# First six tiles of a two-layer hybrid decoder: MLP input handed over in SBUF, initial loads reordered, HBM-to-HBM weight casts in packets of one row

**Profiler page.** The page is one execution under the profiler, slowest core; times in us unless marked ns, Lnnn a source line. Parts: engine busy times, 40 slices in busy tenths (PEclk is TensorE's granted clock), DMA queues, the critical chain, the costliest instruction groups (busy, mean ns, idle before and its releaser), DMA issues.

```text
span 2762.9 us, 53646 instructions; the slowest of 8 cores (2746.9 to 2762.9 us)
## 1 busy us (share of the span) xinstructions
PE 2462.2 (89%) x16251; PEld 1422.9 (51%) x16251; DVE 1513.3 (55%) x3186; ACT 1385.6 (50%) x3367; POOL 809.2 (29%) x1279
## 2 busy tenths in 40 slices
PE   3748999999999999999899999989898779899898
PEld 1425666655555545555555555545454445555454
DVE  1424555655655576555556555455465445567556
ACT  2635565565666533555455534454456665543312
POOL 2423232233233300433333312322344454320000
PEclk7879999999999999999999999999999899999999
DMA  9956547577666976599569562273235322245622
GB/s 164 154 85 174 175 148 203 146 180 189 149 143 131 228 207 232 135 220 173 138 147 211 165 230 85 77 228 111 79 104 171 108 85 84 61 120 163 201 96 96
DMA packets 179107, 414.18 MB, mean 150 GB/s; under 512 B 73280, under 2 KB 109296, under 8 KB 164592
## 3 DMA queue, kind: packets, MB, share of 16 engines
q1 hardware_dynamic: 159408, 334.44, 36.7%
q0 software_dynamic: 19424, 76.32, 20.0%
HBM read 405.11 MB, written 143.65 MB: 199 GB/s over the span
## 4 chain that ended last, share of the span: by engine, by line
PE 61%; ACT 11%; DMA 10%; issue 7%; DVE 6%; POOL 3%; ACTq 0%; SPq 0%; DVEq 0%; POOLq 0%
PE MB L1205 16%; PE MB L1213 16%; PE FB L977 13%; PE BB L1117 5%; DMA hp<-hst 2%; DMA x<-xacc 1%; DMA w_in_sb<-w_in 1%; DMA wu<-w_ub 1%; ACT uT L1460 1%; POOL ft L1856 1%; PE FB L998 1%; ACT ft L1238 1%; PE FB L1022 1%; ACT ft L1243 1%; ACT ft L1245 1%
## 5 line engine op out<-in xcount | busy, mean ns | idle before, releaser
L1205 PE MATMUL MB<-hTm,wu 128*128 128x384 bf16 (+4 forms) x4608 | 710.9, 299 | 55.7 <-DMA hTm<-hp 38.8
L1213 PE MATMUL MB<-wd,uT 128*128 128x512 bf16 (+1 forms) x2880 | 733.5, 384 | 24.2 <-DVE xacc L1712 11.1
L977 PE MATMUL FB<-w_in_sb,hT 128*128 128x512 bf16 (+1 forms) x2504 | 569.8, 372 | 45.4 <-DMA w_in_sb<-w_in 32.0
L1705 DVE TENSOR_TENSOR uT<-uT 128x384 bf16<-128x384 bf16 (+4 forms) x576 | 259.9, 453 | 622.3 <-ACT uT L1460 619.5
L1712 DVE SCALAR_TENSOR_TENSOR xacc<-MB,r2t,xacc 128x512 f32<-128x512 f32 (+1 forms) x720 | 530.3, 745 | 127.9 <-PE MB L1213 118.7
L1205 PEld LDWEIGHTS MB<-hTm,wu 128*128 128x128 bf16 x4608 | 422.9, 99 | 274.2 <-issue 79.3
L1460 ACT ACTIVATE uT<-MB 128x384 bf16<-128x384 f32 (+4 forms) x576 | 244.4, 426 | 493.2 <-PE MB L1205 490.5
L1213 PEld LDWEIGHTS MB<-wd,uT 128*128 128x128 bf16 (+1 forms) x2880 | 268.9, 100 | 284.8 <-issue 53.5
L977 PEld LDWEIGHTS FB<-w_in_sb,hT 128*128 128x128 bf16 x2504 | 244.0, 100 | 290.4 <-issue 75.1
L1238 ACT ACTIVATE ft<-FB,sstat 128x512 f32<-128x512 f32 x135 | 92.7, 687 | 224.8 <-PE FB L977 224.3
L1117 PE MATMUL BB<-w_o_sb,tq 128*128 128x512 bf16 x720 | 170.3, 380 | 5.5 <-ACT tq L1385 5.3
(11 more groups left out here) (214 smaller groups left out, 3443.4 us busy)
## 6 DMA issues: line engine op xcount, KB each, us to landing
wu<-w_ub SPq DMA_DIRECT2D x136, 512.0 KB, 4.8
wd<-w_db SPq DMA_DIRECT2D x68, 1024.0 KB, 6.4
X<-x SPq DMA_DIRECT2D x53, 512.0 KB, 5.2
xp<-X SPq DMA_DIRECT2D x45, 512.0 KB, 4.8
xacc<-xp SPq DMA_DIRECT2D x43, 512.0 KB, 5.7
w_ub<-w_up POOLq DMA_DIRECT2D x40, 512.0 KB, 11.8
w_db<-w_dn POOLq DMA_DIRECT2D x20, 1024.0 KB, 18.0
x<-xacc SPq DMA_DIRECT2D x32, 512.0 KB, 4.7
```

Of the source, the lines that this page charges most:

```text
L977: ins = e.matmul(FB[fb % 2][:, 0:c1 - c0], lhsT=hT[:, kc, :], rhs=w_in_sb[gi][:, kc, :], start=(kc == 0), stop=(kc == 7))
L1205: ins = e.matmul(MB[m % 3][:, 0:ntok], lhsT=wu[:, kc, f0:f0 + 128], rhs=hTm[:, kc, s['c0']:s['c0'] + ntok], start=(kc == 0), stop=(kc == 7))
L1213: ins = e.matmul(MB[m % 3][0:np_, :], lhsT=uT[s['ui']][:, fc, s['off']:s['off'] + np_], rhs=wd[:, fc, half * 512:(half + 1) * 512], start= ...
L1705: e.tensor_tensor(out=u_, in0=u_, in1=u_, op=ALU.mult).then_inc(usq_done.h, usq_done.up(un))
```

**Starting point.**

- times of 3 runs of the kernel before: 2774.08, 3024.68, 3078.95 us
- the profiled execution: 2764.34 us, span of its slowest core 2762.9 us
- granted TensorE clock, mean of this core: 0.961
- PE busy: 2462.2 us (89%)
- PE busy in the first 300 us: 189.2 us
- DVE, ACT, POOL busy: 55%, 50%, 29%
- DMA: 414.18 MB, mean 150 GB/s

**Reference program.**

```python
D_MODEL, D_FF, DEPTH, WINDOW = 1024, 4096, 2, 128

def trunk(x, k_bufs, v_bufs, states, pos0, n_prefix_valid, attn_norm, w_in, att_sinks,
          lower_bounds, hgrn_out_norm, w_o, mlp_norm, w_up, w_down, final_norm):
    for l in range(DEPTH):
        h = rms_norm(x, attn_norm[l])
        # one projection to 2816 columns; sliding-window attention heads beside a
        # chunked gated linear recurrence; both results concatenated
        mix, nk, nv, ns = mixer(h, k_bufs[l], v_bufs[l], states[l], pos0, n_prefix_valid,
                                w_in[l], att_sinks[l], lower_bounds[l], hgrn_out_norm[l])
        x = x + jnp.einsum('ble,ed->bld', mix, w_o[l])
        h = rms_norm(x, mlp_norm[l])
        u = jnp.square(jax.nn.relu(jnp.einsum('bld,df->blf', h, w_up[l])))
        x = x + jnp.einsum('blf,fd->bld', u, w_down[l])
        ...
    return rms_norm(x, final_norm), ...
```

**Modification.** The first six mixed tiles (g < DIRECT = 6) are marked direct. Their output projection adds X and the PSUM result into xacc[:, g] and not back into X; statistics and transposes read from there; the scaled transposes are written into hTm at slot g. Their stores to xp and hp and the loads back are not issued, and the tile counts as ready LAG_D = 4 steps after its output projection. The second group uses slots 3 to 5. All six loads of w_in are issued in the first step, the waits of the other initial weight loads are moved, the second and third input tiles are loaded after a part of w_in has landed, and the loads of the lower bounds and the final gain (LBL) move from tile 1 to tile 6. Two casts of MLP weights move from tile 1 to tile 0 (PRECAST). The HBM-to-HBM casts are given an access pattern that cannot be merged over neighbouring rows.

```diff
@@ -23,8 +23,10 @@
 NPASS = 8
 WGRP = [(0, 512), (512, 768), (768, 1280), (1280, 1792), (1792, 2304), (2304, 2816)]
 BLOCKED = 'blocked'
-PRECAST = [(kind, k) for k in range(1, 6) for kind in ('P1', 'P5', 'KT')]
+PRECAST = [('KT', 0), ('BG', 0)] + [(kind, k) for k in range(1, 6) for kind in ('P1', 'P5', 'KT')]
 LAG = 9
+DIRECT = 6
+LAG_D = 4
 UPLEAD = 1
 KT_AFTER = 'P5'
 LEAD = 3
@@ -131,6 +133,7 @@
         t['xfree'] = t['k'] - 3 if t['k'] >= 3 else None
         if t['kind'] != 'K':
             t['g'] = g
+            t['direct'] = g < DIRECT
             g += 1
     return tiles
 
@@ -177,8 +180,8 @@
 
     def first(kind, n):
         late = {('P1', 0): ('W0', 0), ('P2', 0): ('W0', 1), ('P3', 0): ('W0', 2), ('P4', 0): ('W0', 3), ('P5', 0): ('W0', 4),
-                ('CUM', 0): ('W0', 5), ('KT', 0): ('W0', 6), ('BG', 0): ('GM', 0), ('P0', 1): ('LBL', 0), ('P4', 1): ('LB', 0),
-                ('BG', 1): ('LB2', 0), ('P0', 2): ('W0', 7)}
+                ('CUM', 0): ('W0', 5), ('KT', 0): ('W0', 6), ('BG', 0): ('GM', 0), ('P0', 6): ('LBL', 0), ('P4', 6): ('LB', 0),
+                ('BG', 6): ('LB2', 0), ('P0', 2): ('W0', 7)}
         if (kind, n) in late:
             what, i = late[(kind, n)]
             add(what, None, n=i)
@@ -240,16 +243,18 @@
             wo_fw[half] = t['k']
             add('OW', t, half=half, bank=(2, 0)[half], u=t['w%d' % half])
             yield 1
-        add('XST', t)
+        if not t['direct']:
+            add('XST', t)
         add('H2S', t)
         yield 1
         t['hm'] = []
         for half in range(2):
             t['hm'].append(use('mb'))
             add('H2T', t, half=half, m=t['hm'][half], prior=h2_last[0])
-        add('H2', t)
-        h2_last[0] = t['k']
-        later_ready.append([LAG, t['g']])
+        if not t['direct']:
+            add('H2', t)
+            h2_last[0] = t['k']
+        later_ready.append([LAG_D if t['direct'] else LAG, t['g']])
 
     def B(t):
         t['bq'], t['bk'] = use('b0'), use('b1')
@@ -568,26 +573,48 @@
             wait_fin.discard(slot)
         later(3, fin)
 
+    base = [grp[0]['g'] if grp[0]['direct'] else 0 for grp in groups]
+
+    def member(gi, slot):
+
+        i = slot - base[gi]
+        return groups[gi][i] if 0 <= i < len(groups[gi]) else None
+
+    def following(gi, slot):
+
+        for gn in range(gi + 1, len(groups)):
+            t = member(gn, slot)
+            if t is not None:
+                return gn, t
+        return None, None
+
     def load_h(gi, slot):
-
-        if gi >= len(groups) or slot >= len(groups[gi]) or (gi, slot) in done_h or groups[gi][slot]['g'] not in ready:
+        t = member(gi, slot)
+        if (gi, slot) in done_h:
             return
         done_h.add((gi, slot))
-        add('PLH', groups[gi][slot], gi=gi, slot=slot, u=up_end[slot])
+        if not t['direct']:
+            add('PLH', t, gi=gi, slot=slot, u=up_end[slot])
 
     def load_x(gi, slot):
-        add('PLD', groups[gi][slot], gi=gi, slot=slot, prior=slot_prev[slot])
+        t = member(gi, slot)
+        if not t['direct']:
+            add('PLD', t, gi=gi, slot=slot, prior=slot_prev[slot])
         wait_pro.discard((gi, slot))
 
+    def next_h(gi, slot):
+        gn, t = following(gi, slot)
+        if gn is not None and t['g'] in ready:
+            load_h(gn, slot)
+
     def try_pro(gi, slot):
-        if gi + 1 >= len(groups) or slot >= len(groups[gi + 1]):
+        gn, t = following(gi, slot)
+        if gn is None or t['g'] not in ready or (gn, slot) in done_pro:
             return
-        if groups[gi + 1][slot]['g'] not in ready:
-            return
-        load_h(gi + 1, slot)
-        done_pro.add((gi + 1, slot))
-        wait_pro.add((gi + 1, slot))
-        later(4, lambda: load_x(gi + 1, slot))
+        load_h(gn, slot)
+        done_pro.add((gn, slot))
+        wait_pro.add((gn, slot))
+        later(4, lambda: load_x(gn, slot))
 
     def load_u(half, prior):
         nq = state['q'] + 1
@@ -598,7 +625,9 @@
         for gi, grp in enumerate(groups):
             n = len(grp)
             nh = (n + 1) // 2
-            chunks = [list(range(0, nh)), list(range(nh, n))]
+            b0 = base[gi]
+            chunks = [list(range(b0, b0 + nh)), list(range(b0 + nh, b0 + n))]
+            spare = [s_ for s_ in range(GS) if member(gi, s_) is None]
             prev = None
             for p_ in range(NPASS + 1):
                 for ci, ch in enumerate(chunks):
@@ -607,7 +636,7 @@
                     ups, downs = [], []
                     if p_ == 0:
                         for slot in ch:
-                            t = grp[slot]
+                            t = member(gi, slot)
                             while t['g'] not in ready:
                                 yield BLOCKED
                             load_h(gi, slot)
@@ -620,19 +649,22 @@
                         while any((gi, slot) in wait_pro for slot in ch):
                             later_q.pop(0)[1]()
                             yield 0.5
-                    ntok = sum(rows(grp[s_]) for s_ in ch)
+                    ntok = sum(rows(member(gi, s_)) for s_ in ch)
                     if p_ < NPASS:
                         q = state['q']
                         ui = use('uT') % 2
                         for fc in range(4):
-                            ups.append(dict(q=q, gi=gi, ui=ui, fc=fc, ch=ch, c0=ch[0] * 128, ntok=ntok, ut_free=ut_dn[ui]))
+                            ups.append(dict(q=q, gi=gi, ui=ui, fc=fc, ch=ch, ts=[member(gi, s_) for s_ in ch], c0=ch[0] * 128, ntok=ntok, ut_free=ut_dn[ui]))
                     if prev is not None:
                         pch, pq, pui, pp, pun = prev
                         off = 0
                         for s_ in pch:
                             for half in range(2):
-                                downs.append(dict(t=grp[s_], q=pq, gi=gi, ui=pui, slot=s_, half=half, off=off, p=pp, un=pun))
-                            off += rows(grp[s_])
+                                downs.append(dict(t=member(gi, s_), q=pq, gi=gi, ui=pui, slot=s_, half=half, off=off, p=pp, un=pun))
+                            off += rows(member(gi, s_))
+                    if b0 and ci == 0:
+                        for s_ in spare:
+                            try_pro(gi, s_)
                     if p_ < NPASS and ci == 0:
                         load_u(0, up_last.get(state['q'] - 1))
                         for _ in range(0 if in_sample[0] else CAST_RATE[gi]):
@@ -653,8 +685,8 @@
                             add('SQ', None, **{k: up[k] for k in ('un', 'm', 'ui', 'fc', 'ntok')})
                             iu += 1
                             if p_ == NPASS - 1 and iu == nu:
-                                for s_ in ch + (list(range(n, GS)) if ci else []):
-                                    load_h(gi + 1, s_)
+                                for s_ in ch + (spare if ci else []):
+                                    next_h(gi, s_)
                             if ci == 1 and iu == 2:
                                 load_u(1, up_last[state['q']])
                             us = 1.4 * ntok / 384
@@ -931,6 +963,10 @@
         def xtile(t):
             return X[t['xs']]
 
+        def residual(t):
+
+            return xacc[:, t['g'], :] if t['direct'] else X[t['xs']]
+
         def stat_cols(t):
             if t['kind'] == 'K':
                 return krs[:, t['par']:t['par'] + 1], krs[:, 2 + t['par']:3 + t['par']]
@@ -952,6 +988,15 @@
             for m in t['hm']:
                 en.wait_ge(mb_done[m % 3], m)
             en.wait_ge(r2_rdy, t['k'])
+
+        def x_free(en, t):
+
+            if t['direct']:
+                en.wait_ge(bb_done[2], t['w0'])
+                en.wait_ge(bb_done[0], t['w1'])
+            else:
+                en.wait_ge(xp_st[t['xs']], t['k'])
+                h2_free(en, t)
 
         def wait_x(en, t):
 
@@ -1004,7 +1049,7 @@
                     en.wait_ge(mb_done[m % 3], m - 3)
                     for j in range(4):
                         kc = half * 4 + j
-                        ins = e.transpose(MB[m % 3][:, j * 128:j * 128 + 128], xtile(t)[:, kc * 128:(kc + 1) * 128], identf[:])
+                        ins = e.transpose(MB[m % 3][:, j * 128:j * 128 + 128], residual(t)[:, kc * 128:(kc + 1) * 128], identf[:])
                     ins.then_inc(mb_full.h, mb_full.up(m))
                 elif kd_ in ('P0', 'P1', 'P2', 'P3', 'P4', 'P5'):
                     project(t, int(kd_[1]), s['fb'])
@@ -1198,8 +1243,12 @@
                     m, ntok, c, f0 = s['m'], s['ntok'], 2 * s['q'] + s['fc'] // 2, s['fc'] % 2 * 128
                     wu = wu_ring[c % 3]
                     en.wait_ge((wu_ld if s['q'] < PRE else wu_hw)[c % 3], c)
-                    for slot in s['ch']:
-                        en.wait_ge(hm_ld[slot], s['gi'])
+                    for slot, tt in zip(s['ch'], s['ts']):
+                        if tt['direct']:
```

(47 more changed lines are left out.)

**Forecast.** Initial transfers and the first tiles' DRAM round trip were taken to bound the first 300 us, with PE mostly full afterwards. Terms 27 + 8 + 5 + 5 - 5 = 40 us off 2764.34 us gave 2722 us, range 2685 to 2758.

**Outcome.** Run time went up by 8.5%.

The changed kernel takes 3009.86 us in its profiled execution and 3012.54 us in the median of the comparable ones, against 2764.34 us in the profiled execution of before and 2773.68 and 2774.08 us in the comparable ones beside it. The ratio is 1.0845, 95% interval 1.0813 to 1.0877: 8.5% slower. (Executions of one kernel fall into a quicker and a slower kind, and all times compared here are of the quicker kind.)

What follows compares the result with a forecast made beforehand.

Steps and rivals of the forecast that it cites:

- shorter packets and less traffic: Later in the kernel: about 9 MB less traffic for six tiles and shorter packets ease the queues, perhaps 5 us gained.
- strongest way to the other side: Row packets slow casts, weight loads become new waits: end 60 us later, at 2825 us; over 2% slower had chance 0.04.
- What the hand-over was to bring at the start: Before the first up-projection: removing the second tile's store and load, 31.5 us of chain, 26.8 us PE waiting, counted 27.
- 8 us for a later tile's: A later tile's round trip and the store of X (10.21 us) leave the chain; MLP work fills part, so 8 us.
- That most of it reaches the end: After the start both orders have the same PE work, so most of the 40 us gain should reach the end.
- Reordered initial loads: At the start: PE's 32.0 us wait for w_in stays almost whole, DMA being saturated; 5 us gained.
- The 5 us taken back for earlier weights and casts: MLP asks for first weights some 30 us earlier, while DMA is full, and two casts move there: 5 us lost.

**Why the prediction was wrong.**

**Main cause.** The access pattern given to the HBM-to-HBM casts has an outer dimension of 2, and this put each cast's data on two of the 16 DMA engines. Casts of up weights went from 11.8 to 23.9 us from issue to landing, casts of down weights from 18.0 to 53.2 us. With the old pattern alone put back, the changed kernel took 2777.4 us instead of about 3012, ratio to the kernel before 0.9987 (0.9952 to 1.0023); with the new pattern alone put into the kernel before, it took 3051.55 us in its one comparable run. With 16 in place of 2, and packets still of one row, the ratio was 0.9969 (0.9945 to 0.9993), and with 4 it took 2815 us. So packets of one row don't cost the 8.5%, but the two engines. The packet counts give the number of engines: 68096 extra packets of 4 bytes with an outer size of 2 (14 engines x 64 rows x 76 casts), 29184 with 4 (12 x 32 x 76), none with 16. These small packets come and go with the confinement and were not tested apart, but at 9 ns each they are about 1.3% of the engines' time (an estimate). The page on DMA of the Trainium skill, "DMA: Bandwidth & Descriptors", in its "Rules for kernel authors", warns of just this, that an outermost dimension under 16 confines the whole transfer to that many engines at most; the packet counts agree.

**The step that failed.** The prediction took the casts' new pattern to be a matter of packet size, and gave shorter packets and less traffic a gain of 5 us; it never asked over how many engines the 128 rows are dealt out when the outermost size of the pattern is 2. It is a term of the sum with the wrong sign and off by a factor of near 50: the change of pattern costs about 3012.5 - 2777.4 = 235 us in this kernel. That shorter packets ease the queues is shown by no run: one-row packets over 16 engines gave 0.9969 (0.9945 to 0.9993) and the old ones 0.9987 (0.9952 to 1.0023), which overlap. The prediction's strongest way to the other side named the right place, casts slower and weight loads turning into waits, but priced it at 60 us and the chance of over 2% slower at 0.04. The size was within reach of the trace of before: the 1 MB of a down cast went in 32 packets of 32768 bytes at a median of 3.73 us, and two engines alone would need 16 x 3.73 = 60 us for them (an estimate), against the 18.0 us that such a cast took. It came to 53.2 us. (The terms of the sum, 40 us, also give 2724 us and not the 2722 us that stands there; it changes nothing.)

**How slower casts reach PE.** By three ways, each seen in PE's waits of the changed kernel. PE's wait for the copied up weights rose from 6.9 to 105.3 us. Their loads start wide and end narrow: just after one of them was issued, 12.4 data packets of SyncE's queue were open at once on average, and in its last part 0.8; from 440 to 620 us such loads landed in 22.2 us instead of 4.8. That this last part is the share of the two engines that a cast holds fits the numbers but is inferred, as the trace doesn't number the engines. The trip of the later tiles through DRAM slowed down too: PE's wait for it rose from 12.0 us after the first 300 us to 82.5 us. And GpSimd, which issues the casts, waits in its program for the fourth last cast: between 97.5 and 139.9 us it computed nothing, and PE waited 42.5 us for its next product. GpSimd's wait for that cast was 25.5 us; with 4 in place of 2 it was 12.5 us, with 16 it was 2.0 us and with the old pattern 3.1 us. The 15.4 us behind it, for which the profile names no cause, stay open. What these waits leave of the 246 us is mostly the clock: the same matmuls kept PE busy for 38 us longer at a mean granted clock of 0.926 instead of 0.961.

**What the hand-over was to bring at the start: right.** The prediction took 27 us out of the first 300 for the first tiles' trip through DRAM, and 8 us for a later tile's. With the hand-over alone in the kernel before, the first MLP matmul started at 143.8 us instead of 174.4, the wait for the first input tiles of the MLP was gone, and PE had done at least 26 us more of work by 300 us. The 8 us can't be told apart in that.

**That most of it reaches the end: wrong.** With the hand-over alone the ratio was 1.0015 (0.9994 to 1.0036), although PE was 260 of 16251 weight loads ahead at 300 us. It had lost 184 of them by 1000 us and all by 2400 us. That both orders have the same PE work from then on, the prediction's reason, doesn't make them equally fast. The order of steps is fixed on the host, and an MLP that starts earlier changes all later interleaving of mixer and MLP. What exactly takes the lead away is not settled. Part of it is seen: PE's wait for VectorE's part of the attention output rose from 31.8 to 52.2 us. It was 45.4 to 52.2 us in all five kernels with the hand-over at the old pace, and 31.8 and 25.2 us in the two without it. That fewer MLP matmuls stand between the attention steps would explain it, but was not counted. A try to win the lead back by pacing the first stage more slowly let PE do 94 weight loads more between 2000 and 2400 us and 234 fewer from 1000 to 2000 us, and ended at 2808 us. So the lost lead cannot be put down to the later of these stretches alone.

**Reordered initial loads: small, as said.** The prediction gave them 5 us. PE's wait for w_in in the first 300 us was 29.4 us with the hand-over alone and 23.6 us with the loads reordered too; in the total time neither differs measurably from the kernel before (1.0015 and 0.9987). The 5 us taken back for earlier weights and casts were small as well: with the old pattern PE waited 11.1 us for GpSimd's ke where casts stand earlier, and 4.2 us in the first 300 us where they don't.

**What to carry to other kernels.**

Read a DMA's access pattern from the outside in. In these casts the outermost size was the number of DMA engines that carried the data (2, 4 or 16), so settle it before thinking about packet sizes; 16 took the loss away. A DMA share that falls while waits on DMA rise, with many 4-byte packets in the queue's counts, is how such a transfer looked in this profile. And a wait removed from the start of a statically interleaved kernel is a gain only if the later order can keep the lead; compare the work done by several points of the span, not just the gap that closed.

**What the runs showed of the hardware.**

- By its packet counts, a cast of 128 rows with an outer size of 2 sent 64 data packets to each of two engines, and 64 packets of 4 bytes to each of the other 14. Casts to 0.5 MB of bf16 took 23.9 us and to 1 MB 53.2 us, against 9.1 to 14.4 and 18.6 to 24.8 us over 16 engines with data packets of the same size (medians by core).
- Median packet times in GpSimd's queue were 324 ns for 4096 bytes, 624 to 648 ns for 8192 and 3727 ns for 32768 bytes. The large packets of before took more per byte (0.114 ns) than the one-row ones of the changed kernel (0.076 to 0.079 ns, with mostly two open at once instead of 16), and still the kernel's time hardly changed between large packets and one-row packets over 16 engines.
- Issuing a cast of up weights took GpSimd 508 ns with the old pattern, 825 ns with an outer size of 2, 723 ns with 4 and 548 ns with 16.
